# Hybrid encoder trunk: attention tables made in the first feed-forward, tile 15 normed after the exponent of step 0

### Which function is being tuned?

```python
def reference(x, ...):
    h = x
    for i in range(DEPTH):                      # DEPTH = 2
        u = rms_norm(h, norm_mix[i])
        if i % N_MIXERS == 0:
            h = h + retention_mixer(u, ret_w_in[j], ret_w_out[j], ret_decay_fwd[j],
                                    ret_decay_bwd[j], cos_r, sin_r)
        else:
            h = h + attention_mixer(u, attn_w_in[j], attn_w_out[j], attn_q_norm[j],
                                    attn_k_norm[j], cos_a, sin_a)
        u = rms_norm(h, norm_mlp[i])
        h = h + sq_relu_mlp(u, mlp_w1[i], mlp_w2[i])   # square(relu(h @ w1)) @ w2
    return rms_norm(h, final_norm)
```

```python
    q = apply_rope(rms_norm(q, q_gain), cos, sin) * (ATTN_HEAD_DIM ** -0.5)
    k = apply_rope(rms_norm(k, k_gain), cos, sin)
```

### Which lines change?

Five edits:

- GpSimd, behind the retention heads: a wait for 5 projected tiles, one weight load, a wait for 9, one weight load; in sequence 0 a wait for 12 and `tables_in(0)`; then two weight loads. Before, it was `attention_tables()` in sequence 0 and then four weight loads.
- GpSimd, quarter 0 of feed-forward 0 in sequence 0: `attention_tables` is cut into `table_part(i, part)`, one of the four products each. Behind the square m = 1, 3, 5, 7 of block t stands part 0, 1, 2, 3 of table t; part 0 waits for the write of the table before, part 3 issues its own write. Behind all squares come two weight loads, `tables_in(1)`, the tables 4 to 7, and two weight loads.
- GpSimd, quarter 3 of feed-forward 0: the one weight load goes ahead of the key and query work instead of behind the first pair (number 34, the second query matrix).
- ScalarE: the norm of tile 15 goes from the end of quarter 3 to behind the exponent of step 0.
- VectorE: the scaling of tile 14 goes behind the products and sums of key pair 10.

```diff
--- before.py
+++ after.py
@@ -1003,8 +1003,9 @@
                                 kv_stat(s, c - 5)
                             if c - 1 in Q_AFTER:
                                 q_stat(s, Q_AFTER[c - 1])
-                            u_free(s, 1, c)
-                            norm_sums(c, U[:, c % 2, :], s, 4)
+                            if c < 15:
+                                u_free(s, 1, c)
+                                norm_sums(c, U[:, c % 2, :], s, 4)
                         if q == 3 and l == 1:
                             if c < 2:
                                 u_free(s, 3, c)
@@ -1064,6 +1065,9 @@
                     if n >= 3:
                         e.wait_ge(p_av, STEPS * s + n - 2)
                     e.activation(PT[n % 3], P2(2 * (n % 2)), AF.Exp, scale=128.0 ** -0.5).then_inc(a_exp, 1)
+                    if n == 0:
+                        u_free(s, 1, 15)
+                        norm_sums(15, U[:, 1, :], s, 4)
                     for c in (12, 14):
                         if tile_step["k", c] + 2 == n:
                             kv_stat(s, c)
@@ -1319,9 +1323,12 @@
                         e.memset(va[:, :, :, 128:130], 1.0).then_inc(d_va, 1)
                     for c in range(16):
                         if q == 3 and l == 0 and c >= 5 and c % 2 == 1:
-                            norm_after(s, l, c - 1)
+                            if c < 15:
+                                norm_after(s, l, c - 1)
                             kv_products(s, c - 5)
                             kv_sums(s, c - 5)
+                            if c == 15:
+                                norm_after(s, l, c - 1)
                         if q == 3 and l == 0 and c - 1 in Q_AFTER:
                             q_tile(s, Q_AFTER[c - 1], (2, 3))
                         add_tile(s, 1 + 4 * l + q, c, p_w2, 16 * (8 * s + 4 * l + q) + c + 1)
@@ -1583,25 +1590,21 @@
                 e.dma_start(out=at_d[i * 256:(i + 1) * 256, :].rearrange("(c p) f -> p c f", p=128),
                             in_=TQA.rearrange("p a b c d -> p a (b c d)")).then_inc(m_atw, 16)
 
-            def attention_tables():
-                tables_in(0)
-                e.wait_ge(m_qkg, 16)
-                for i in range(8):
-                    if i == 4:
-                        tables_in(1)
-                    if i % 4 == 0:
-                        e.wait_ge(m_csa, 16 * (i // 4 + 1))
-                        e.wait_ge(m_csb, 16 * (i // 4 + 1))
-                    if i > 0:
-                        e.wait_ge(m_atw, 16 * i)
-                    c = 2 * (i % 4)
-                    for w in range(2):
-                        for m in range(2):
-                            gv = QKG[:, 2 * m:2 * m + 2, :]
-                            ins = e.tensor_tensor(
-                                TQA[:, :, m, w, :].rearrange("p a (b c) -> p a b c", c=64),
-                                CSA[:, w, c:c + 2, :].unsqueeze(2).to_broadcast([128, 2, 2, 64]),
-                                gv.unsqueeze(1).to_broadcast([128, 2, 2, 64]), op=ALU.mult)
+            def table_part(i, part):
+                if i == 0 and part == 0:
+                    e.wait_ge(m_qkg, 16)
+                if i % 4 == 0 and part == 0:
+                    e.wait_ge(m_csa, 16 * (i // 4 + 1))
+                    e.wait_ge(m_csb, 16 * (i // 4 + 1))
+                if i > 0 and part == 0:
+                    e.wait_ge(m_atw, 16 * i)
+                c, w, m = 2 * (i % 4), part // 2, part % 2
+                gv = QKG[:, 2 * m:2 * m + 2, :]
+                ins = e.tensor_tensor(
+                    TQA[:, :, m, w, :].rearrange("p a (b c) -> p a b c", c=64),
+                    CSA[:, w, c:c + 2, :].unsqueeze(2).to_broadcast([128, 2, 2, 64]),
+                    gv.unsqueeze(1).to_broadcast([128, 2, 2, 64]), op=ALU.mult)
+                if part == 3:
                     ins.then_inc(g_at, 1)
                     tables_out(i)
 
@@ -1610,18 +1613,26 @@
                     for t in range(4):
                         for m in range(1, 8, 2):
                             relu_square(s, l, q, t, m)
+                            if s == 0 and l == 0 and q == 0:
+                                table_part(t, m // 2)
                     if l == 1 and q == 0:
                         load_weights(2)
                     if l == 0 and q == 3:
+                        load_weights()
                         for c in range(5, 16):
                             if c % 2 == 1:
                                 kv_rotate(s, c - 5)
                                 kv_scale(s, c - 5)
-                            if c == 5:
-                                load_weights()
                             if c - 1 in Q_AFTER:
                                 q_rotate(s, Q_AFTER[c - 1])
                                 q_scale(s, Q_AFTER[c - 1])
+                    elif s == 0 and l == 0 and q == 0:
+                        load_weights(2)
+                        tables_in(1)
+                        for i in range(4, 8):
+                            for part in range(4):
+                                table_part(i, part)
+                        load_weights(2)
                     else:
                         load_weights(4)
 
@@ -1681,9 +1692,14 @@
             for s in range(NSEQ):
                 for h in range(4):
                     retention_head(s, h)
+                e.wait_ge(p_o, 16 * s + 5)
+                load_weights()
+                e.wait_ge(p_o, 16 * s + 9)
+                load_weights()
                 if s == 0:
-                    attention_tables()
-                load_weights(4)
+                    e.wait_ge(p_o, 12)
+                    tables_in(0)
+                load_weights(2)
                 mlp(s, 0)
                 attention(s)
                 mlp(s, 1)
```

### Where does the old version spend its time?

The page is one execution under the profiler, slowest core; times in us unless marked ns, Lnnn a source line. Parts: engine busy times, 40 slices in busy tenths (PEclk is TensorE's granted clock), DMA queues, the critical chain, the costliest instruction groups (busy, mean ns, idle before and its releaser), DMA issues.

```text
span 3854.9 us, 59716 instructions; the slowest of 8 cores (3810.7 to 3854.9 us)
## 1 busy us (share of the span) xinstructions
PE 3761.2 (98%) x20480; PEld 1832.0 (48%) x20480; DVE 1604.5 (42%) x2374; ACT 1624.4 (42%) x2827; POOL 1032.5 (27%) x931
## 2 busy tenths in 40 slices
PE   7999998999999999999999999999999999999999
PEld 3444443444445665444444444444444466644444
DVE  4545562333354334322255755432223633342224
ACT  3534551222246886111236554421113488831113
POOL 2434453221134200122214544311122431021111
PEclk8889999999999999999999999999999999999999
DMA  9221249624336231322382222883122453113212
GB/s 186 46 43 39 54 85 200 117 48 100 88 62 100 54 56 31 69 44 44 39 191 45 42 46 46 146 150 54 23 44 37 93 91 55 34 35 61 44 23 88
DMA packets 406467, 275.14 MB, mean 71 GB/s; under 512 B 269696, under 2 KB 366080, under 8 KB 405664
## 3 DMA queue, kind: packets, MB, share of 16 engines
q0 software_dynamic: 97552, 116.53, 19.2%
q1 hardware_dynamic: 305168, 142.21, 17.1%
q10 hardware_dynamic: 3456, 12.58, 1.3%
HBM read 275.46 MB, written 41.94 MB: 82 GB/s over the span
## 4 chain that ended last, share of the span: by engine, by line
PE 85%; DVE 3%; ACT 3%; DMA 3%; issue 3%; SPq 2%; POOL 1%; ACTq 0%; DVEq 0%; POOLq 0%
PE psall L349 79%; PE psall L348 5%; DMA sb_uT<-sb_U 2%; SPq L1721 2%; ACT sb_M L1066 1%; DMA sb_ring<-ret_w_in 1%; DVE sb_st L1188 1%; DVE sb_U L1116 0%; DVE sb_M L1403 0%; ACT sb_U L813 0%; PE psall L417 0%; DVE sb_M L1259 0%; ACT sb_M L893 0%; DMA sb_M<-yg_scr 0%; ACT sb_st L791 0%
## 5 line engine op out<-in xcount | busy, mean ns | idle before, releaser
L349 PE MATMUL psall<-sb_uT,sb_ring 128*128 128x512 bf16 x5120 | 1130.9, 382 | 1.6 <-ACT sb_M L809 0.8
L349 PE MATMUL psall<-sb_ring,sb_M 128*128 128x512 bf16 x5056 | 1102.3, 380 | 22.9 <-DVE sb_M L1259 19.5
L349 PE MATMUL psall<-sb_ring,sb_uT 128*128 128x512 bf16 x3328 | 844.3, 389 | 11.5 <-DMA sb_uT<-sb_U 2.8
L349 PEld LDWEIGHTS psall<-sb_ring,sb_M 128*128 128x128 bf16 x5056 | 495.5, 98 | 624.1 <-issue 31.3
L349 PEld LDWEIGHTS psall<-sb_uT,sb_ring 128*128 128x128 bf16 x5120 | 502.4, 98 | 609.3 <-issue 40.9
L973 ACT ACTIVATE sb_M<-psall 128x512 f32<-128x512 f32 x512 | 305.0, 597 | 1117.7 <-PE psall L349 1109.0
L1259 DVE TENSOR_TENSOR sb_M<-sb_M,psall 128x1024 f32<-128x1024 f32 x288 | 351.4, 1221 | 615.2 <-PE psall L349 594.9
L1066 ACT ACTIVATE sb_M<-psall 128x1024 bf16<-128x1024 f32 x512 | 512.7, 1023 | 58.5 <-PE psall L349 38.9
L1569 POOL TENSOR_TENSOR sb_M<-sb_M 128x512 bf16<-128x512 f32 x256 | 267.1, 1044 | 1003.1 <-ACT sb_M L973 1003.1
L349 PEld LDWEIGHTS psall<-sb_ring,sb_uT 128*128 128x128 bf16 x3328 | 328.9, 100 | 422.4 <-issue 98.2
L1274 DVE TENSOR_TENSOR sb_M<-sb_M 128x512 bf16<-128x512 f32 x256 | 180.4, 705 | 645.9 <-ACT sb_M L973 645.7
(11 more groups left out here) (101 smaller groups left out, 2301.2 us busy)
## 6 DMA issues: line engine op xcount, KB each, us to landing
sb_ring<-mlp_w POOLq DMA_DIRECT2D x64, 1024.0 KB, 12.5
sb_M<-x SPq DMA_DIRECT2D x40, 512.0 KB, 5.6
sb_ring<-ret_w_in POOLq DMA_DIRECT2D x16, 1024.0 KB, 11.5
yg_scr<-sb_M SPq DMA_DIRECT2D x128, 128.0 KB, 1.8
y<-sb_M SPq DMA_DIRECT2D x32, 512.0 KB, 3.9
sb_M<-x ACTq DMA_DIRECT2D x24, 512.0 KB, 7.9
sb_ring<-ret_w_in POOLq DMA_DIRECT2D x16, 512.0 KB, 11.6
sb_ring<-ret_w_out POOLq DMA_DIRECT2D x8, 1024.0 KB, 8.9
```

The costliest lines, as they stand in the source:

```text
L349: return e.matmul(out, w, x, start=start, stop=stop)
```

### How long did it take before?

| | |
|---|---|
| median of 3 runs | 3824.63 us (3819.76 to 3860.54) |
| profiled execution | 3856.51 us, span of its slowest core (0) 3854.9 us |
| spans of the 8 cores | 3854.9, 3844.2, 3848.5, 3830.9, 3810.7, 3819.6, 3811.5, 3818.5 us |
| their mean granted TensorE clock | 0.981, 0.982, 0.988, 0.988, 0.995, 0.995, 0.995, 0.995 |
| busy on core 0 | PE 3761.2, ACT 1624.4, DVE 1604.5, POOL 1032.5 us |

### Did it help?

New time over old: 0.996, so close to no change.

| | before | after |
|---|---|---|
| median of 20 runs each | 3825.91 us | 3810.82 us |
| span of the profiled execution, slowest core | 3854.9 us | 3807.1 us |
| mean granted clock of that core | 0.981 | 0.996 |

The ratio is 0.996, with an interval of 0.9947 to 0.9973: 15 us less, between 10 and 20. The 48 us between the two profiled spans are no measure of the change, as cores 0 to 3 ran at a lower clock in the profile of before. Stages can be compared all the same, core by core, since each begins and ends with a mark of TensorE's own.

What follows compares the result with a forecast made beforehand. TensorE, busy for 98% of the span, was taken to bound the kernel. The terms -10 + 14.6 - 12.8 = -8.2 us, taken off the median of 3824.63, gave 3816 us, range 3800 to 3845.

Steps and rivals of the forecast that it cites:

- Spread slots: GpSimd's weight loads behind the retention heads: waiting for 5 and 9 tiles gains nothing; they still go out after the projection.
- Tables out of the projection: Projection of sequence 0: without table reads, writes and products it gets 10 us shorter, bounds 2 to 15.
- Rival B: Projection of sequence 0: its stall is not the tables' doing, gain only 2 us, total 3824 us; chance 0.2.
- Tables in the feed-forward: First feed-forward, sequence 0: late reads and a late write stall TensorE 7.3 and 5.3 us, plus 2 low clock: cost 14.6.
- The landings behind it: GpSimd's queue in the first feed-forward: reads land behind two weight loads, at 716.3; table 0's write behind four, at 735.5.
- Exponent ahead of the norm: Entry into attention: shorter wait before step 2, no low clock; scores of step 3 start 5.1 us earlier, step 0's wait included.
- The 0.72 us before step 0: TensorE's wait before the scores of step 0 goes, as pair 10's products no longer follow tile 14's scaling on VectorE.
- Earlier load of the second query matrix: End of feed-forward 0: loading before the transposes begin removes a 1.3 us wait for one of them, per sequence.
- A: First feed-forward: table reads or writes pass the weights; first stall at most 4 us, second absent, total 3806 us; chance 0.12.
- C: Table writes land late, as inside the projection; at 10 us each the total is 3839 us; chance 0.1.
- D: Spreading works and weights go out early; the feed-forward's first stall shrinks, total 3806 us; chance 0.02.

Runs made afterwards that it cites:

- writes_in_projection: loads_parted plus eight 512 KB writes by GpSimd during the projection of sequence 0, nobody reading them; that projection took 127.0 us against 116.2.
- exp_only: The kernel before with only the norm of tile 15 behind the exponent of step 0; step 0's scores to fifth value product, sequence 0: 16.2 us instead of 20.6.
- load_only: The kernel before with only the second query matrix loaded early; quarter 1's start to the scores of step 0, sequence 0: 367.4 us against 370.5.
- loads_parted: The changed kernel with first-half table reads ahead of the weights and the second two weight loads after block 0's squares; ratio to before 0.9903.

### Why was the prediction right, and where it was off?

The direction was right, and so was the mechanism in the main: a gain from the projection that the feed-forward gives back, and a gain at the entry into attention. The gain was 8.2 us in the forecast and 15 measured. By its own steps:

- **Spread slots, nothing.** Held: the loads go out with the end of the projection.
- **Tables out of the projection, -10 us.** Held: -8.7 between the two profiles, -10.8 between the means of five and six kernels. writes_in_projection shows that the writes alone bring back 7.5 to 11 us; it does not exclude a small share of the products or reads. Rival B, a stall of its own, is the 6.3 us of idleness that stay.
- **Tables in the feed-forward, +14.6 us.** This term was mis-sized; it measured +10.6. The places and the causes of both stalls held. The forecast had 12.6 us of delay at tile 17 and 2 us of low clock behind the second stall. First stall: forecast 7.3 us, measured 8.3 in the mean (6.5 to 10.3), followed by 2.0 us of low clock. Second stall: forecast 5.3, measured 0.3 (0 to 1.0). On the profiled core tile 17 starts 13.1 us late, as the first stall and the low clock behind it had used up nearly all of the write's lateness. What failed is the step from there: the 2 us of low clock after the second stall did not come, as a stall of 1 us leaves none. The other 2 us are that the mean core's tile 17 was 10.6 late and not 12.6: the write of table 0 released GpSimd between S + 35.1 and S + 39.9, at S + 37.2 in the mean, which the forecast, made from one core, did not see.
- **The landings behind it.** They held in order and in rough size, not each. On the profiled core the reads released GpSimd at S + 23.4, 3.0 us after the forecast S + 20.4. The write landed at S + 39.7, forecast S + 39.6, partly by luck: the fourth weight landed at S + 38.5 and not at S + 36.1, and the write followed it by 1.2 us and not by 3.5.
- **Exponent ahead of the norm, -4.4 us without the wait of step 0.** Held: -4.6 and -4.0, and exp_only shows it alone. The wait that follows, before the scores of step 3, was 0.36 us instead of 0.8 on the profiled core. The clock stayed at full level, as forecast.
- **The 0.72 us before step 0.** Failed: they did not go. The transposed query tile was due at the same moment, and the wait passed to it. I had named what is late next for step 2, but not for step 0.
- **Earlier load of the second query matrix, -1.3 us per sequence.** Right in kind, too small: -3.1 and -2.1 in load_only. The term was one core's wait of 1.31 us; the mean core waited 2.4 us in sequence 0, and on some cores low clock came behind it.
- **Rivals.** A (reads that pass the weights) falls with the landings. C (late writes in the second half) did not come: these waits were 2.6 us each. D falls with the first point.

The sum with the measured terms is -8.7 + 10.6 - 3.1 - 4.6 + 0.2 - 1.9 - 4.0 = -11.5; two of the errors, 4.0 in the cost and 2.4 in the load, went the same way and explain why more was gained than forecast. Against them stand 1.3 us in the projection and the 0.72 us of each sequence that did not go. The remaining 3.6 us to the 15.1 between the medians, 2.2 on cores 4 to 7, are not settled; the interval covers them.

### What carries over to other kernels?

When transfers are moved off a busy stage, look at what stands ahead of them in the queue that they are moved to: here short reads behind two large weight loads gave back all that the move had gained, and putting the reads first and the second pair of loads later kept both. Two latenesses on one chain did not add here, the larger one counted; and of a wait that is removed, ask what ends last next, for each wait of its own. The size of a wait is to be read from several cores before it is priced.

### What did the runs show of the hardware that was not expected?

The length of a stall alone did not decide whether the clock fell. After 3.77 us of idleness the granted clock was 0.66 over 8.2 us, but after 3.36 us in the projection 160 matmuls took 34.69 us, as at full level. Shorter stalls than that were followed by the low level: 3 us at 0.50 behind one of 2.37 us (loads_parted, core 5, 565.7), and 1.7 us lost behind one of 2.50 us (before, core 3). The stalls of about 1 us behind the changed exponent left it at 1.00.

Eight writes of 512 KB, one at a time, lengthened a stage of 116 us by 11, though they moved only 4 MB. The core's DMA engines had little room there: packets took 93% of their time in that stage without the writes, and 97% with them.
